# Sparse attention of a fused block: outputs of two pairs side by side, six homes for the transposed weights, scores moved ahead of the outputs

## The edit

`nsa_PT` becomes a list of six places; the four added ones lie in memory that is free by then (the keys of the window branch move from chunk 10 of `nT` to chunk 9). Outputs run after units 3, 7, 11 and 15, two pairs at a time, instead of after every second unit. The scores of pair 1 go to the banks `ps5` and `ps7`, so that those of pairs 0 and 1 stand together; the scores of pair 2 stand ahead of `compress`, those of pair 6 between the transposes of unit 9 and the retention's scores, the others ahead of outputs, or alone after unit 5. The two compressed outputs join outputs of pairs; the compressed transposes and the retention's output move one dense step back, away from the transposes of units 6 and 11. `compress`, which writes `ps7`, waits for the logits of pair 1.

```diff
-        nsa_PT = cut(R, 768, "p (s n) -> p s n", s=2)
+        nsa_PT = [cut(at, 384) for at in (R, R + 384, R - 6912, R - 6528, R - 5376, R - 4224)]
...
+        def nsa_turned(u):
+            return nsa_PT[u % 4 if u < 14 else u - 10]
+
+        def nsa_scores(u):
+            at = ((ps5, ps7) if u // 2 == 1 else (ps23[:, 0:512], ps23[:, 512:1024]))[u % 2]
+            return at[:, 0:S], at[:, S:384]
...
-                else:
-                    pe.wait_ge(ttr_done, UNIT0[l] + 2 * p)
+                elif p > 1:
+                    pe.wait_ge(ttr_done, UNIT0[l] + (2 if p == 2 else 2 * p))
...
-                k = [nT[64 * e:64 * e + 64, 8 + 2 * br, :] for e in range(2)]
+                k = [nT[64 * e:64 * e + 64, 8 + br, :] for e in range(2)]
...
                 pe.wait_ge(stg_d, STG0[l] // 2 + 3)
+                pe.wait_ge(ttr_done, UNIT0[l] + 4)
                 for m in range(16):
...
                 ahead(4)
                 nsa_transposes(l, (5,), 3)
+                ahead(1)
                 nsa_pair_scores(l, 0)
-                ahead(3)
                 nsa_pair_scores(l, 1)
-                ahead(3)
-                small = {6: lambda: compressed_transposes(l), 7: lambda: lru_gates(l), 9: lambda: retention_scores(l, (0, 1)), 10: lambda: retention_scores(l, (2, 3)),
-                         11: lambda: retention_output(l)}
+                ahead(5)
+                small = {7: lambda: lru_gates(l), 9: lambda: (nsa_pair_scores(l, 6), retention_scores(l, (0, 1))), 10: lambda: retention_scores(l, (2, 3))}
+                between = {6: lambda: compressed_transposes(l), 11: lambda: retention_output(l)}
                 late = {0: lambda: compress(l), 1: lambda: compressed_operands(l), 2: lambda: compressed_scores(l),
-                        7: lambda: compressed_output(l, 0), 8: lambda: retention_transposes(l),
-                        10: lambda: compressed_output(l, 1), 14: lambda: retained_acts(l)}
+                        8: lambda: retention_transposes(l), 14: lambda: retained_acts(l)}
+                scores = {0: 2, 3: 3, 5: 4, 7: 5, 11: 7}
                 for u in range(16):
                     ahead(AHEAD_A[u])
                     nsa_weight_transposes(l, u)
                     if u in small:
                         small[u]()
-                    ahead(AHEAD_B[u])
-                    if u % 2:
+                    ahead(1)
+                    if u in between:
+                        between[u]()
+                    ahead(AHEAD_B[u] - 1)
+                    if u in scores:
+                        nsa_pair_scores(l, scores[u])
+                    if u % 4 == 3:
+                        nsa_output(l, u // 2 - 1)
                         nsa_output(l, u // 2)
-                        if u // 2 + 2 < 8:
-                            nsa_pair_scores(l, u // 2 + 2)
+                    if u in (7, 11):
+                        compressed_output(l, u // 4 - 1)
                     if u in late:
                         late[u]()
```

More of the change, by code:

```diff
@@ L948, in nsa_pair_scores @@
                 q = [nT[64 * e:64 * e + 64, c, :] for e in range(2)]
-                k = [nT[64 * e:64 * e + 64, 8 + 2 * br, :] for e in range(2)]
+                k = [nT[64 * e:64 * e + 64, 8 + br, :] for e in range(2)]
                 for e in range(2):
-                    pe.matmul(ps23[:, 512 * e:512 * e + S], q[e][:, 128:256], k[e][:, :], start=True, stop=True)
+                    pe.matmul(nsa_scores(2 * p + e)[0], q[e][:, 128:256], k[e][:, :], start=True, stop=True)
                 for e in range(2):
-                    mm = pe.matmul(ps23[:, 512 * e + S:512 * e + 384], q[e][:, 0:128], k[e][:, 0:128], start=True, stop=True)
+                    mm = pe.matmul(nsa_scores(2 * p + e)[1], q[e][:, 0:128], k[e][:, 0:128], start=True, stop=True)
                 mm.then_inc(s_ready, 2)
@@ L980, in nsa_output @@
                 for e in range(2):
-                    pe.matmul(o[64 * e:64 * e + 64, :], v(0, e), nsa_PT[:, e, 0:S], start=p % 4 == 0, stop=False)
+                    pe.matmul(o[64 * e:64 * e + 64, :], v(0, e), nsa_turned(2 * p + e)[:, 0:S], start=p % 4 == 0, stop=False)
                 for e in range(2):
-                    mm = pe.matmul(o[64 * e:64 * e + 64, 128:S], v(1, e), nsa_PT[:, e, S:384], start=False, stop=p == 7)
+                    mm = pe.matmul(o[64 * e:64 * e + 64, 128:S], v(1, e), nsa_turned(2 * p + e)[:, S:384], start=False, stop=p == 7)
                 if p == 7:
@@ L1530, in units @@
                 weights = nsa_weights if ph < 2 else lambda u: block_P[:, u % 4, :]
-                PT = nsa_PT if ph < 2 else big_PT
+                PT = nsa_turned if ph < 2 else lambda u: big_PT[:, u % 4, :]
                 def staged(p):
@@ L1555, in transposed @@
                         act.wait_ge(t_ready, PCH0[ph] + u + 1)
-                        act.activation(PT[:, u % (2 if ph < 2 else 4), :], t_bank(ph, u, 0)[:, 0:384], ACT.Copy).then_inc(pt_a, 1)
+                        act.activation(PT(u), t_bank(ph, u, 0)[:, 0:384], ACT.Copy).then_inc(pt_a, 1)
                 if start == "stage":
@@ L2139, in logits @@
                         m1, m0 = spread(bias_of(bu)[:, 255:256], [(-1, S)]), spread(bias_of(bu)[:, 127:128], [(-1, 128)])
-                    s1, s0 = [ps23[:, 512 * (u % 2) + a:512 * (u % 2) + b] for a, b in ((0, S), (S, 384))]
+                    s1, s0 = nsa_scores(u) if ph < 2 else [ps23[:, 512 * (u % 2) + a:512 * (u % 2) + b] for a, b in ((0, S), (S, 384))]
                     dve.tensor_tensor_reduce(out=weights(u)[:, 0:S], in0=s1, in1=m1, scale=-1.0, scalar=3.0e38,
@@ L2368, in nsa_transposed @@
                     dve.wait_ge(stg_ps, STG0[l] + c + 1)
-                    at, k = (None, (2, 2), None, (6, 2), None, (10, 1))[c]
+                    at, k = (None, (2, 2), None, (6, 2), None, (9, 1))[c]
                     dve.tensor_scalar(nT[:, at:at + k, :].rearrange("p c n -> p (c n)"), nsa_bank[c][:, 0:S * k],
```

## The program it belongs to

```python
def hybrid_layer(x, w_in, w_out, ...):
    proj = x @ w_in
    (rq, rk, rv, rg, nq, nkc, nvc, nks, nvs, nkw, nvw, ng, ngl, lx, lg) = jnp.split(proj, IN_SPLIT_POINTS, axis=-1)
    y_ret = retention(rq, rk, rv) * jax.nn.silu(rg)
    y_nsa = nsa(nq, nkc, nvc, nks, nvs, nkw, nvw, ngl, cmp_pos, cmp_w) * jax.nn.silu(ng)
    y_lru = rg_lru(lx, conv_w, conv_b, w_a, b_a, w_x, b_x, lam) * jax.nn.silu(lg)
    y = jnp.concatenate([y_ret, y_nsa, y_lru], axis=-1) @ w_out
    return layer_norm(DEEPNORM_ALPHA * x + y, ln_g, ln_b)
...
        # nsa(): eight heads, 64 wide, two key groups; of each head three branches
        p_w = masked_softmax(jnp.einsum('bgrqd,bgkd->bgrqk', qb, kwb), m_w)
        o_w = jnp.einsum('bgrqk,bgkd->bgrqd', p_w.astype(dt), vwb)
    return gb[..., 0:1] * o_c + gb[..., 1:2] * o_s + gb[..., 2:3] * o_w
```

## Where the time went without the edit

| what | value |
|---|---|
| time, median of 3 runs | 904.14 us (903.77 to 904.65) |
| the profiled execution's own time | 903.69 us |
| its span in the trace | 901.9 us |
| PE busy | 893.8 us (99%) |
| DVE busy | 624.6 us (69%) |
| ACT busy | 488.9 us (54%) |
| chain that ended last | PE 85%, DVE 8%, ACT 4%, issue 1%, DMA 1% |
| granted clock of TensorE | 1.0 |

### Its profile

One profiled execution on the slowest core, in us unless ns is written; L12 is line 12 of the kernel. 1 busy time (PEld: TensorE's weight loads), 2 busy tenths in 40 slices (PEclk: granted clock), 3 DMA queues, 4 the chain that ended last, 5 costly groups with the idle time before them and its releaser, 6 DMA issues.

```text
span 901.9 us, 13857 instructions
## 1 busy us (share of the span) xinstructions
PE 893.8 (99%) x5614; PEld 766.3 (85%) x5614; DVE 624.6 (69%) x1084; ACT 488.9 (54%) x733; POOL 40.2 (4%) x69
## 2 busy tenths in 40 slices
PE   9999999999999999999999999999999999999998
PEld 7987888987888888877999988888877799998886
DVE  5679877779977998785766644456788586664441
ACT  7555747555747754565555543346567465554330
POOL 2600010000000000000000000000000000000000
PEclk9999999999999999999999999999999999999999
DMA  8953454632445478632565555657464265555540
GB/s 296 324 191 98 137 187 145 228 100 95 140 141 184 145 250 251 182 109 86 155 188 190 189 197 177 221 164 231 123 206 126 93 227 187 188 188 188 185 162 24
DMA packets 79455, 155.55 MB, mean 172 GB/s; under 512 B 5656, under 2 KB 7864, under 8 KB 79392
## 3 DMA queue, kind: packets, MB, share of 16 engines
q1 hardware_dynamic: 75200, 142.81, 48.5%
q0 software_dynamic: 4192, 11.85, 4.9%
HBM read 153.54 MB, written 1.11 MB: 171 GB/s over the span
## 4 chain that ended last, share of the span: by engine, by line
PE 85%; DVE 8%; ACT 4%; issue 1%; DMA 1%; SPq 0%; DVEq 0%; ACTq 0%
PE ps L755 17%; PE ps L757 17%; PE ps L756 16%; PE ps L786 8%; PE ps L787 7%; PE ps L788 7%; DVE w_lo L1881 3%; ACT w_hi L1396 1%; PE ps_mid L965 1%; PE ps_mid L981 1%; PE ps L1056 1%; DVE area L2382 1%; ACT y_tok L1522 1%; PE ps_mid L951 1%; DMA w_raw<-in_w_in 1%
## 5 line engine op out<-in xcount | busy, mean ns | idle before, releaser
L1881 DVE TENSOR_TENSOR w_lo<-w_raw,w_hi 128x2048 fp32r<-128x2048 f32 x133 | 299.9, 2260 | 156.8 <-ACT w_hi L1396 156.6
L1396 ACT ACTIVATE w_hi<-w_raw 128x2048 fp32r<-128x2048 f32 x133 | 250.9, 1890 | 189.4 <-PE ps L757 139.0
L755 PE MATMUL ps<-w_hi,act_hi 128*128 128x512 f32 (+1 forms) x446 | 178.1, 399 | 0.3
L757 PE MATMUL ps<-w_hi,act_lo 128*128 128x512 f32 (+1 forms) x446 | 171.2, 384 | 0.0
L756 PE MATMUL ps<-w_lo,act_hi 128*128 128x512 f32 (+1 forms) x446 | 170.9, 383 | 0.0
L755 PE MATMUL ps<-w_hi,hid 128*128 128x512 f32 x296 | 116.3, 393 | 0.1
L757 PE MATMUL ps<-w_hi,hid 128*128 128x512 f32 x296 | 115.4, 390 | 0.0
L756 PE MATMUL ps<-w_lo,hid 128*128 128x512 f32 x296 | 115.3, 389 | 0.0
L786 PE MATMUL ps<-act_hi,w_hi 128*128 128x256 f32 x384 | 110.8, 289 | 0.4 <-DVE act_lo L2080 0.4
L787 PE MATMUL ps<-act_lo,w_hi 128*128 128x256 f32 x384 | 107.6, 280 | 0.0
L788 PE MATMUL ps<-act_hi,w_lo 128*128 128x256 f32 x384 | 107.5, 280 | 0.0
(11 more groups left out here) (369 smaller groups left out, 1239.4 us busy)
## 6 DMA issues: line engine op xcount, KB each, us to landing
w_raw<-in_ffn_w SPq DMA_DIRECT2D x64, 1024.0 KB, 5.3
w_raw<-in_w_in SPq DMA_DIRECT2D x21, 1024.0 KB, 6.0
w_raw<-in_a_w_qkv SPq DMA_DIRECT2D x18, 1024.0 KB, 5.0
w_raw<-in_b_w_qkv SPq DMA_DIRECT2D x12, 1024.0 KB, 5.1
w_raw<-in_w_out SPq DMA_DIRECT2D x8, 1024.0 KB, 4.9
w_raw<-in_b_w_o SPq DMA_DIRECT2D x4, 1024.0 KB, 5.0
w_raw<-in_w_in SPq DMA_DIRECT2D x12, 256.0 KB, 5.9
w_raw<-in_w_in SPq DMA_DIRECT2D x4, 512.0 KB, 3.6
```

What stands on the lines that cost most here:

```text
L755: pe.matmul(o, ah, wh, start=first, stop=False)
L757: mm = pe.matmul(o, al, wh, start=False, stop=last)
L1396: act.activation(w_hi[:, c % RING, :, 0:n], w_raw[:, c % RAW, :, 0:n], ACT.Copy).then_inc(w_hi_done, 1)
L1881: dve.tensor_tensor(lo, w_raw[:, c % RAW, :, 0:n], hi.bitcast(F), ALU.subtract).then_inc(w_lo_done, 1)
```

## Measured

Change in run time: +0.13%.

The changed kernel takes 905.24 us, the median of 20 runs (904.22 to 907.54); the kernel before, timed beside it, 904.12 us (903.65 to 906.33). The ratio is 1.0013, 95% interval 1.0007 to 1.0018: about 1.1 us slower, where 1.5 us faster was forecast.

The account below looks back on a forecast made before the run. TensorE, busy 99% of the span, was taken to set the pace, so only seams and waits could be won: 904.14 - 1.15 (seams) - 0.4 (waits) = 902.6 us, range 901.2 to 904.1.

Parts of the forecast that it names:

- TensorE sets the pace, and only 0.8 us of waits are in its way: Where the change acts: TensorE busy 99% of the span, waiting 0.8 us in both hybrid layers; only seams and waits winnable.
- 0.4 us of the old waits: Counted as won from TensorE's waits for ScalarE's copy of transposed weights (0.5 us) and for the compressed weights (0.3 us).
- its rival: TensorE, arriving earlier, waits at compressed transposes and `compress`: 3.0 us new waits, 906.0 us; slower by over 0.2% given 0.06.
- A seam between dense steps and small products costs 0.19 us, and closing seams wins 1.15 us in both layers: On TensorE, each group costs 0.09 us in, 0.10 out; about four seams saved per layer, less give-backs, 0.58 us per layer.
- the small products themselves as only moved: In both hybrid layers nothing is computed less: an output's body, 0.80 us on TensorE, keeps its length wherever it stands.
- the two groups that it split off: Compressed transposes and retention's output, now apart on TensorE, give back about 0.09 us each per layer.
- The wait for ScalarE's copy of the transposed weights would go, that for the compressed weights stay or grow: TensorE's 0.5 us wait at a pair's second transposed weights should go; its 0.3 us compressed-weights wait may stay or grow.
- The way to the slower side: TensorE waits for VectorE and ScalarE at compressed transposes and `compress`, 1.5 us per layer: 906.0 us; over 0.2% slower, 0.06.
- the 0.2% that had a chance of 0.51: Whole-kernel time within 0.2% of before was given 0.51; faster by over 0.2% (under 902.33 us) 0.43, slower 0.06.

## Looking back

### Why the prediction was wrong

**TensorE sets the pace, and only 0.8 us of waits are in its way.** Right for the kernel before, and the step at which the prediction failed: it took the waits of the old order for those of the new one. In its sum 0.4 us of the old waits were won and new ones stood at nothing; they had a place in its rival alone. In the changed kernel TensorE idles 4.2 us at waits in the two layers, 3.4 us more, all of it for VectorE. A wait of nothing in a profile doesn't say how much slack there was; at the retention's output it was about 0.5 us. VectorE's centred values can be used 11.7 us after the start of the retention's transposes; TensorE came for them after 12.2 us of its own work, and now comes after 10.8 us. It idles 0.80 us there in each layer.

**The main cause of the measured loss is that wait at the retention's output, with the clock that falls behind it in some executions.** The wait itself is 1.6 us of idle time in both layers together; in the profiled execution the granted clock then went to 0.50 for some 3 us in layer 0, which cost 1.56 us. With the recurrence's square put behind the centred values on VectorE, and TensorE's order unchanged, the wait is gone, the clock stayed at 1.000 in all 11 executions, and the kernel takes 0.9995 of the time before (0.9986 to 1.0004). With the output of pair 4 put back ahead of the retention's output it takes 1.0000 (0.9991 to 1.0009), with the whole second half in the old order 1.0002. With only the second half changed it takes 1.0012, the full loss. The mean clock was down to 0.998 in six of 20 executions of the changed kernel and two of 11 of this last one, in none of the others'. Most of the loss is there without the fall: the 13 executions of the changed kernel with a clock of 1.000 are 0.7 us longer than the kernel before (904.79 against 904.12 us), of a loss of 1.1 us, and with only the second half changed the six at 1.000 are 1.2 us longer (905.77 against 904.58 us). The six executions at 0.998 are 2.2 us longer than those 13; one fall, as profiled, explains 1.56 us of it, and the rest stays open.

**A seam between dense steps and small products costs 0.19 us, and closing seams wins 1.15 us in both layers.** The mechanism was right, the size too small: less idle time and the clock's fall, the two layers' sections are 156.0 us before and 153.7 us after, so at least 2.3 us were won, 0.9 us of them in the first half of the units and 1.4 us in the second; by the estimate that counts each wait from start to start it is about 3.4 us. The prediction took the small products themselves as only moved. But outputs side by side also shorten each other: two take 1.45 us together, 0.80 us each alone, and eight such joins at 0.15 us make 1.2 us. The other way, it priced the two groups that it split off at about 0.09 us each, half of what its own seam costs, and gave no reason for leaving the other half out.

**Why nothing of this was left.** What a closed seam gives TensorE, the next wait takes, since VectorE and ScalarE were not made faster. With only the first half of the units changed, the new order won 0.9 us and new idle time took 1.1 us. With the whole change and the square moved out of the way of the centred values, the wait at the retention's output went and the idle time at the gated retention grew from 0.6 to 1.8 us.

**The wait for ScalarE's copy of the transposed weights would go, that for the compressed weights stay or grow.** Both held: the first, 0.5 us, is gone from the waits, the second went from 0.3 to 0.54 us. With the first half of the units put back both are as they were (0.5 and 0.3 us).

**The way to the slower side.** It was seen in kind: 3.0 us of new waits of TensorE on the other engines, which would make 906.0 us. The kernel did get slower, and idle time grew by 3.4 us; the loss of 0.13% stays within the 0.2% that had a chance of 0.51, but on the side that the range left out. But of the places named `compress` waits for nothing, and the compressed transposes only 0.2 us longer than before. The retention's output, from whose front two bodies of work were taken away, was not looked at.

### What to carry to other kernels

When small work is moved away from in front of a step, ask how long the engine that feeds the step needs, and how much work the pace setter has left in between, both counted from the same start; the profile's list of waits shows only where that difference is already negative. Price a wait by the starts on either side of it, not by its idle time alone: 0.80 us of idle time set the output back by 0.97 us here. Seams saved on the busiest engine were worth no more here than the slack at the next places where it meets the others. A short wait on TensorE can also cost more than itself: here 0.80 us drew 1.56 us of a slower clock behind it in some executions.

### What was not expected of the hardware

An idle time of 0.80 us on TensorE, followed by some 2.5 us of narrow products (128x64), was at times followed by a fall of the granted clock from 1.00 to 0.50 for about 3 us, in layer 0 of one execution and in layer 1 of another, while the same 0.80 us in the other layer was not. In three kernels with the same narrow products and without the wait (the square moved, the output of pair 4 put back, the second half in the old order) all 33 executions had a mean clock of 1.000. In the first of them TensorE idles 0.9 us in each layer at the gated retention instead, with four transposes and wide dense products behind it, and in its 11 executions the clock didn't fall. That speaks for the wait together with the narrow products, and not for the wait alone; no run was made to part the two.

Small products of one shape side by side were cheaper than each alone by 0.15 us beyond the seam with the dense steps, 1.45 against 1.60 us for two.
